# Weights in transfers of two units: 2 MB DMAs into pairs of ring places

## The chip, the cores and the metric

The kernel runs on one core of a Trainium2 chip. Its time is the device time of one execution in microseconds (us), the median of several. The profile is of one execution.

## The reference

A trunk of two layers on 256 tokens of width 2048, all in float32:

```python
for l in range(DEPTH):                                   # 2 layers
    xn = rms_norm(x, attn_norm[l])
    proj = xn @ w_in[l]                                  # 2048 x 6149, columns of three head groups
    ...                                                  # 6 differential, 5 stick-breaking, 5 forgetting heads
    mixed = jnp.concatenate([from_heads(oa), from_heads(ob), from_heads(oc)], axis=-1)
    x = x + mixed @ w_out[l]                             # 2048 x 2048
    x = x + moe_ffn(rms_norm(x, ffn_norm[l]), w_router, router_bias, w_gate[l], w_up[l], w_down[l])
```

`moe_ffn` sends each token to 2 of 16 experts; an expert is a gate, an up (2048 x 512 each) and a down matrix (512 x 2048). All 16 experts' weights are read in each layer.

## The kernel before

**Weights.** The host lays all large weights out in units of 128 partitions x 2048 float32, which is 8 KB a partition and 1.049 MB a unit. A layer has 48 units of `w_in`, 16 of `w_out` and 192 of the experts, 512 units in both layers, counted here from 0 in each layer where no layer is named. A unit is used as two halves of 1024 columns.

**The ring.** Units land in a ring. In the projections it has four places, `raw[:, 0..3]`; in the expert stage it has eight, the four further ones in the space of `proj`, which is free then. One loop on SyncE's queue, `load`, issues all of them in order, one DMA a unit. Before each it waits on `lo_ready` until the unit that had the place four (or eight) earlier has been used up.

**From the ring to TensorE.** ScalarE copies a half rounded into `wh` (`cut`, L568; in the expert stage `part_cut`, L577), VectorE subtracts that from the raw half into `wl` (L1188, L1196), and then the place's half is free. TensorE multiplies `wh` and `wl` with the high and low parts of the activations (L848 to L850 in the projections, L1001 to L1003 and L1017 to L1019 for the experts). ScalarE waits for a unit's landing (`raw_landed0` to `raw_landed7`, one semaphore a place) before its first half. `wh` and `wl` have four places (`CUT`), six in the expert stage, and a cut waits on `cut_free` for TensorE to be done with its place.

**The order on ScalarE in the projections** is one written out by hand, a step a half `n`: the cut of half `n` + 3 first, then the step's part of the attention heads, in program order:

```python
for n in range(NC // 2 - LEAD, HALVES):
    if n + LEAD < HALVES:
        cut(n + LEAD)
    during(n)
```

The first parts of `during` are outputs of heads, turned weights of heads (`turned`, L655, into `wT`), query and key copies, exponentials, and the sums of squares of a column block (`head_squares`, L681), from which VectorE makes the norms that scale queries and keys in `proj` (L1250). TensorE reads `wT` in `output` (L969, L971) and the scaled rows in `turn` (L899).

**GpSimd** has its own queue. After an early step of the attention (`dT_ready`) it copies x twice from DRAM to DRAM, 2 MB each, into the table of the experts' results (`picks`, L486). In the expert stage it gathers the tokens of an expert and scatters the results. At the stage's end it reads the table back in four transfers of 1 MB (L547), the first two when the last unit of place 5 has landed and the others at that of place 7:

```python
slot = f"raw_landed{DEEP - 3 + k}"
e.wait_ge(S[slot], t_.due(slot, 16 * NE * EXP_UNITS // DEEP))
```

The expert stage has 16 steps of an expert each. Its order of parts is `gggguuggddggdduudduudduu` (halves of gate, up and down), and eight halves of down, four units, remain for the end. There ScalarE cuts six halves, and then turns out the last up products (`up_out`, L768), which TensorE turns (L992) and multiplies by the down parts.

Of the kernel before, what the change touches and what calls it, by code (L numbers as in the profile page):

```python
# [24 lines left out]
P = 128  # L25
D, SEQ, DEPTH = 2048, 256, 2
NT = SEQ // P
# [7 lines left out]
NE, NG, F = 16, 4, D // 4  # L35
# [8 lines left out]
UNIT = 4 * COLS  # L44
HALF = UNIT // 2
PART = 2 * D * F // (P * UNIT)
IN_UNITS = WIN * D // (P * UNIT)
# [3 lines left out]
RAW = 4  # L51
DEEP = 8
# [110 lines left out]
def shape_constants():  # L163
# [26 lines left out]

FIXED = {
    "gain_landed": (16, 0), "small_landed": (32, 0), "rows_stored": (16 * NT, 0),
    "raw_landed5": (0, 2 * NE * EXP_UNITS), "raw_landed7": (0, 2 * NE * EXP_UNITS), "picks_filled": (32, 0), "picks_landed0": (0, 16 * NT), "picks_landed1": (0, 16 * NT), "last_out": (0, 4),
    "joined": (0, 4), "x_ready": (2 * NT, 0), "x_cols": (4, 4), "sq_ready": (HA + HC, 0), "gains_ready": (1, 0), "rows_squared": (2, 0),
    "rows_ready": (NT, 0), "rows_gained": (1, 0), "root_ready": (1, 0), "gain_free": (1, 0), "t_banked": (3 * NC // 2, 0), "t_hi": (3 * NC // 2, 0),
    "t_lo": (3 * NC // 2, 0), "qk_ready": (IN_UNITS // 4 - 1, 0), "f_hi": (1, 0), "f_lo": (1, 0), "f_banked": (1, 0), "f_ready": (1, 0),
# [117 lines left out]
def trunk(nc, x_in, in_units, forget_w, out_units, expert_units, norms, small_in, const_in, router_in,  # L314
          rows_dram, picks_dram, out):
    with ExitStack() as ctx:
# [62 lines left out]
        def sml(name):  # L379
# [9 lines left out]

        spare = proj[:, :, :].rearrange("p t n -> p (t n)")  # L390
        ring = [raw[:, j, :] for j in range(RAW)] + [spare[:, j * UNIT:(j + 1) * UNIT] for j in range(DEEP - RAW)]
        gathered = [spare[0:SLOTS, (4 + b) * D:(5 + b) * D] for b in range(2)]
        picked = [spare[:, 4 * D:5 * D], spare[:, 5 * D:6 * D], rows[:, 1, :], wide[:, :]]
        last_rows = rows[SLOTS:STACK, 0, :]
# [20 lines left out]
            "start_landed const_landed x_landed out_stored router_ready hi_ready lo_ready cut_free block_out "  # L415
            "xt_banked xt_hi xt_lo gate_out gate_turned up_out up_turned sigmoid act_ready act_hi act_lo "
            "out_ready out_free proj_free "
            "act_done dve_done fence").split() + [k for k in FIXED if k not in ("cut_free", "block_out", "raw_landed5", "raw_landed7")]}
        for i in range(DEEP):
            S[f"raw_landed{i}"] = sem(f"raw_landed{i}")  # L420
        for i in range(2):
            S[f"gather_landed{i}"] = sem(f"gather_landed{i}")
# [10 lines left out]
        @block.sync  # L433
        def _(e):
            late = CN["before"][0]
            e.dma_start(const[:, 0:late], const_in[:, 0:late]).then_inc(S["start_landed"], 16)
            e.dma_start(router_raw, router_in).then_inc(S["start_landed"], 16)
            for t in range(NT):
                e.dma_start(x[:, t, :], x_in[t * P:(t + 1) * P, :]).then_inc(S["x_landed"], 16)
            e.dma_start(const[:, late:CONST], const_in[:, late:CONST]).then_inc(S["const_landed"], 16)  # L440
            t_ = tally(e, counted=("lo_ready", "proj_free"))

            def load(units, at, slots=RAW, behind=RAW):
                for j in range(slots):

                    e.wait_ge(S["lo_ready"], t_.due("lo_ready", 2) + 2 * (DEEP - (behind if j < RAW else slots)))
                    e.dma_start(ring[j], units[bass.ds(at + j, 1)].rearrange("o p n -> (o p) n"))\
                        .then_inc(S[f"raw_landed{j}"], 16)

            for layer in t_.layers():  # L450
                with t_.loop(e.Fori(0, IN_UNITS // RAW)) as i:
                    load(in_units, layer * IN_UNITS + i * RAW)
                with t_.loop(e.Fori(0, OUT_UNITS // RAW)) as i:
                    load(out_units, layer * OUT_UNITS + i * RAW)
                e.wait_ge(S["proj_free"], t_.due("proj_free"))
                t_.fence()
                with t_.one_round():
                    load(expert_units, layer * (NE * EXP_UNITS), DEEP)
                    with t_.loop(e.Fori(1, NE * EXP_UNITS // DEEP)) as i:
                        load(expert_units, layer * (NE * EXP_UNITS) + i * DEEP, DEEP, DEEP)  # L460
                    t_.decide()
                    e.wait_ge(S["picks_landed1"], t_.due("picks_landed1", 16 * NT))
                    t_.fence()

            for j in range(4):
                e.wait_ge(S["x_cols"], t_.due("x_cols") + 4 * DEPTH)
                for t in range(NT):
                    c = slice(j * COLS, (j + 1) * COLS)
                    e.dma_start(out[t * P:(t + 1) * P, c], x[:, t, c]).then_inc(S["out_stored"], 16)
            e.wait_ge(S["out_stored"], 16 * 4 * NT)  # L470
# [3 lines left out]
        def _(e):  # L474
            t_ = tally(e, start={"out_ready": 1},
                       counted=("xt_banked", "out_ready", "scattered0", "scattered1"))
            for layer in t_.layers():
# [43 lines left out]
                with t_.one_round():  # L521
                    e.wait_ge(S["tables_ready"], t_.due("tables_ready"))
                    t_.fence()
                    gather(0)
                    gather(1)
                    for k in range(NE + 1):
                        if k < NE:

                            e.wait_ge(S["xt_banked"], t_.due("xt_banked", 2))
                            t_.fence()  # L530
                        if k + 2 == FIRST:
                            e.wait_ge(S["tables_ready"], t_.due("tables_ready"))
                            t_.fence()
                        if k + 2 < NE:
                            gather(k + 2)
                        if k >= 3:
                            freed(k - 3)
                        if 2 <= k < LAST + 2:
                            scatter(k - 2)
                    t_.decide()  # L540
                    for k in range(2 * NT):
                        if k % NT == 0:

                            slot = f"raw_landed{DEEP - 3 + k}"
                            e.wait_ge(S[slot], t_.due(slot, 16 * NE * EXP_UNITS // DEEP))
                            t_.fence()
                        e.dma_start(picked[k], picks_dram[k * P:(k + 1) * P, :])\  # L547
                            .then_inc(S[f"picks_landed{k // NT}"], 16)
                    for k in range(2):
                        e.wait_ge(S[f"picks_landed{k}"], t_.due(f"picks_landed{k}", 16 * NT))  # L550
                    e.wait_ge(S["out_ready"], t_.due("out_ready", NE - LAST))
# [3 lines left out]
        def _(e):  # L555
            act_ = nc.scalar.activation
            t_ = tally(e, start={"block_out": 2}, counted=(
                "cut_free", "block_out", *(f"raw_landed{j}" for j in range(DEEP)),
                "xt_banked", "gate_turned", "act_ready", "out_free", "act_done"))
            normed = [i for j in sorted(NORMED) for i in NORMED[j]]  # L560

            def cut(h, slots=RAW, first=0):

                j = (first + h // 2) % slots
                if h % 2 == 0:
                    e.wait_ge(S[f"raw_landed{j}"], t_.due(f"raw_landed{j}", 16))
                e.wait_ge(S["cut_free"], t_.due("cut_free"))
                act_(wh[:, h % CUT, :], ring[j][:, h % 2 * HALF:(h % 2 + 1) * HALF], ACT.Copy)\  # L568
                    .then_inc(S["hi_ready"], 1)

            def part_cut(h, at, first=False):

                j = (at + h // 2) % DEEP
                if h % 2 == 0:
                    e.wait_ge(S[f"raw_landed{j}"], t_.due(f"raw_landed{j}", 16))
                e.wait_ge(S["cut_free"], t_.due("cut_free"))
                act_(high[part_slot(h, first)], ring[j][:, h % 2 * HALF:(h % 2 + 1) * HALF], ACT.Copy)\  # L577
# [1263 lines left out]
```

## Time and profile before

| what | value |
|---|---|
| time, median of 3 runs | 2032.61 us (2031.21 to 2032.73) |
| the profiled execution's own time | 2025.42 us |
| its span from first to last instruction | 2023.4 us |
| TensorE busy | 1880.3 us (93%) |
| VectorE busy | 1596.6 us (79%) |
| ScalarE busy | 1434.8 us (71%) |
| DMA, mean over the span | 288 GB/s, 582.09 MB in 82861 packets |
| weight units issued by SyncE | 512 DMAs of 1024 KB |

The busy shares are means over stages of two kinds: the projections with attention (about 0 to 450 us and 1015 to 1455 us) and the experts (about 476 to 1005 us and 1480 to 2010 us). Short names in rows: PE is TensorE, DVE VectorE, ACT ScalarE, POOL GpSimd, SPq the queue of SyncE.

### The profile page before, as it was taken

Reading aid. Unit: us, or ns where it says so; the run is one execution under the profiler, and the core shown is the slowest. Engines: PE = TensorE matmul, PEld = TensorE weight load, DVE = VectorE, ACT = ScalarE, POOL = GpSimd, SP = SyncE. Lnnn points to the kernel's source line nnn. Section 1 sums busy time; section 2 is a strip of 40 time slices with the busy share of each in tenths; the row PEclk is TensorE's granted clock in tenths of the full one; section 3 lists DMA queues with packets and bytes.
Section 4 is the critical chain, followed back from the end, with each engine's and each line's share of the span. In section 5 each row is a group of like instructions: output and inputs, shape, how many; then the busy total and the mean of one; then the engine's idle time right before and its main releaser. Section 6 shows DMA issues by size and latency. Waiting matters only on the chain.

```text
span 2023.4 us, 30741 instructions
## 1 busy us (share of the span) xinstructions
PE 1880.3 (93%) x9018; PEld 1514.4 (75%) x9018; DVE 1596.6 (79%) x2290; ACT 1434.8 (71%) x2279; POOL 85.4 (4%) x86
## 2 busy tenths in 40 slices
PE   7999999997999999999899998999989999999897
PEld 6877777886777777777678777778767777777775
DVE  5567667557999999889875676765589999998897
ACT  5465665446899888889665556654469988888894
POOL 0000000001000000000000000000010000000000
PEclk9999999996999999999999999999979999999999
DMA  7644444565999999999846343445579999999996
GB/s 271 220 173 149 146 146 146 187 229 206 400 407 412 406 396 412 386 398 422 338 167 228 137 172 133 146 146 191 204 267 394 406 407 417 410 406 377 401 410 237
DMA packets 82861, 582.09 MB, mean 288 GB/s; under 512 B 11662, under 2 KB 11918, under 8 KB 13166
## 3 DMA queue, kind: packets, MB, share of 16 engines
q1 hardware_dynamic: 75600, 542.01, 68.9%
q0 software_dynamic: 7168, 38.94, 5.6%
q8 instruction: 46, 0.75, 0.2%
q14 instruction: 47, 0.39, 0.1%
HBM read 575.91 MB, written 29.36 MB: 299 GB/s over the span
## 4 chain that ended last, share of the span: by engine, by line
PE 56%; DMA 14%; DVE 10%; issue 10%; ACT 9%; ACTq 0%; DVEq 0%; SPq 0%
PE bank L848 9%; PE bank L850 9%; PE bank L849 9%; DMA raw<-in_expert_units 7%; DMA proj<-in_expert_units 7%; PE bank L1001 5%; PE bank L1003 4%; PE bank L1017 3%; PE bank L1019 3%; PE bank L1018 3%; ACT wh L577 3%; DVE wl L1196 2%; PE bank L992 2%; ACT wh L568 2%; DVE xl L1196 1%
## 5 line engine op out<-in xcount | busy, mean ns | idle before, releaser
L1188 DVE TENSOR_TENSOR wl<-raw,wh 128x1024 fp32r<-128x1024 f32 x256 | 311.4, 1223 | 266.1 <-ACT wh L568 265.8
L568 ACT ACTIVATE wh<-raw 128x1024 fp32r<-128x1024 f32 x256 | 270.0, 1058 | 333.3 <-PE bank L850 331.3
L848 PE MATMUL bank<-wh,xh 128*128 128x512 f32 x1024 | 415.1, 405 | 5.9 <-DVE xl L1234 3.7
L850 PE MATMUL bank<-wh,xl 128*128 128x512 f32 x1024 | 401.1, 392 | 0.0
L849 PE MATMUL bank<-wl,xh 128*128 128x512 f32 x1024 | 399.9, 391 | 0.0
L1196 DVE TENSOR_TENSOR wl<-raw,wh 128x1024 fp32r<-128x1024 f32 x256 | 303.0, 1221 | 36.0 <-ACT wh L577 35.3
L1196 DVE TENSOR_TENSOR wl<-proj,wh 128x1024 fp32r<-128x1024 f32 x256 | 303.0, 1221 | 25.7 <-ACT wh L577 24.5
L577 ACT ACTIVATE wh<-raw 128x1024 fp32r<-128x1024 f32 x256 | 261.1, 1052 | 57.6 <-PE bank L1019 22.4
L577 ACT ACTIVATE wh<-proj 128x1024 fp32r<-128x1024 f32 x256 | 261.8, 1052 | 45.8 <-PE bank L1019 21.8
L1001 PE MATMUL bank<-wh,xh 128*128 128x512 f32 x648 | 271.4, 419 | 4.5 <-DVE xh L1632 3.0
L1003 PE MATMUL bank<-wl,xh 128*128 128x512 f32 x648 | 263.1, 406 | 0.0
L848 PEld LDWEIGHTS bank<-wh,xh 128*128 128x128 f32 x1024 | 193.3, 189 | 50.5 <-issue 7.6
L850 PEld LDWEIGHTS bank<-wh,xl 128*128 128x128 f32 x1024 | 192.7, 188 | 42.9
L849 PEld LDWEIGHTS bank<-wl,xh 128*128 128x128 f32 x1024 | 193.4, 189 | 36.2
L1196 DVE TENSOR_TENSOR xl<-raw,xl 128x1024 fp32r<-128x1024 f32 x128 | 153.4, 1220 | 5.2 <-ACT xl L577 4.7
L1196 DVE TENSOR_TENSOR xl<-proj,xl 128x1024 fp32r<-128x1024 f32 x128 | 153.2, 1220 | 4.3 <-ACT xl L577 4.0
L1001 PEld LDWEIGHTS bank<-wh,xh 128*128 128x128 f32 x648 | 128.5, 198 | 34.9 <-DVE wl L1196 3.8
L1017 PE MATMUL bank<-wh,actT 128*128 128x512 f32 x376 | 152.1, 405 | 2.2 <-DVE actT L1649 2.2
L1001 PE MATMUL bank<-xl,xh 128*128 128x512 f32 x376 | 147.6, 393 | 2.5 <-DVE xl L1196 2.5
L1018 PE MATMUL bank<-wl,actT 128*128 128x512 f32 x376 | 148.5, 395 | 0.0
L1019 PE MATMUL bank<-wh,actT 128*128 128x512 f32 x376 | 148.5, 395 | 0.0
L1003 PEld LDWEIGHTS bank<-wl,xh 128*128 128x128 f32 x648 | 128.3, 198 | 26.4
(245 smaller groups left out, 2731.0 us busy)
## 6 DMA issues: line engine op xcount, KB each, us to landing
raw<-in_expert_units SPq DMA_DIRECT2D x192, 1024.0 KB
proj<-in_expert_units SPq DMA_DIRECT2D x192, 1024.0 KB
raw<-in_in_units SPq DMA_DIRECT2D x96, 1024.0 KB
raw<-in_out_units SPq DMA_DIRECT2D x32, 1024.0 KB
expert_rows<-rows POOLq DMA_DIRECT2D x4, 1024.0 KB, 5.1
proj<-picks POOLq DMA_DIRECT2D x4, 1024.0 KB, 7.8
x<-in_x SPq DMA_DIRECT2D x2, 1024.0 KB, 6.6
wide<-in_norms POOLq DMA_DIRECT2D x2, 1024.0 KB, 4.9
```

The costliest lines, as they stand in the source:

```text
L568: act_(wh[:, h % CUT, :], ring[j][:, h % 2 * HALF:(h % 2 + 1) * HALF], ACT.Copy)\
L577: act_(high[part_slot(h, first)], ring[j][:, h % 2 * HALF:(h % 2 + 1) * HALF], ACT.Copy)\
L848: mm(out, xh[:, at, tok], rh, start=start, stop=False)
L849: mm(out, xh[:, at, tok], rl, start=False, stop=False)
L850: return mm(out, xl[:, at, tok], rh, start=False, stop=stop)
L1001: mm(bank[m][:, :], stacked[b][:, 2 * h + c, :], high[j][:, k], start=(h + c == 0), stop=False)
L1003: last = mm(bank[m][:, :], stacked[b][:, 2 * h + c, :], low[j][:, k], start=False, stop=(h == PART - 1 and c == 1))
L1017: mm(o, actT[:, k, 0:STACK], high[j][:, r], start=(k == 0), stop=False)
L1018: mm(o, actT[:, k, 0:STACK], low[j][:, r], start=False, stop=False)
L1019: last = mm(o, actT[:, k, SLOTS:SLOTS + STACK], high[j][:, r], start=False, stop=(k == 3))
L1188: v.tensor_tensor(wl[:, h % CUT, :], ring[(first + h // 2) % slots][:, h % 2 * HALF:(h % 2 + 1) * HALF], wh[:, h % CUT, :].bitcast(F32), A ...
L1196: v.tensor_tensor(low[j], ring[(at + h // 2) % DEEP][:, h % 2 * HALF:(h % 2 + 1) * HALF], high[j].bitcast(F32), ALU.subtract).then_inc(S[" ...
```

## The change

The host swaps partitions and units of each two neighbouring units, so that a partition's rows of both, 16 KB, lie together in DRAM. `load` moves two units by one DMA of 2 MB into two neighbouring places, seen as one (`twin`). It waits until both places are free. Only the even places keep a landing semaphore, and ScalarE waits once for a pair, ahead of its first half. GpSimd's two waits at the end of the expert stage move to the semaphores of the pairs that hold places 5 and 7. All other instructions stay as they are.

```diff
-    "raw_landed5": (0, 2 * NE * EXP_UNITS), "raw_landed7": (0, 2 * NE * EXP_UNITS), ...
+    "raw_landed4": (0, 2 * NE * EXP_UNITS), "raw_landed6": (0, 2 * NE * EXP_UNITS), ...
...
+        twin = [raw[:, j:j + 2, :].rearrange("p a n -> p (a n)") for j in range(0, RAW, 2)] + \
+               [spare[:, j * UNIT:(j + 2) * UNIT] for j in range(0, DEEP - RAW, 2)]
...
-        for i in range(DEEP):
+        for i in range(0, DEEP, 2):
             S[f"raw_landed{i}"] = sem(f"raw_landed{i}")
...
             def load(units, at, slots=RAW, behind=RAW):
-                for j in range(slots):
-
-                    e.wait_ge(S["lo_ready"], t_.due("lo_ready", 2) + 2 * (DEEP - (behind if j < RAW else slots)))
-                    e.dma_start(ring[j], units[bass.ds(at + j, 1)].rearrange("o p n -> (o p) n"))\
+                for j in range(0, slots, 2):
+
+                    e.wait_ge(S["lo_ready"], t_.due("lo_ready", 4) + 2 * (DEEP - (behind if j < RAW else slots)))
+                    e.dma_start(twin[j // 2], units[bass.ds(at + j // 2, 1)].rearrange("o p n -> (o p) n"))\
                         .then_inc(S[f"raw_landed{j}"], 16)
...
                 with t_.loop(e.Fori(0, IN_UNITS // RAW)) as i:
-                    load(in_units, layer * IN_UNITS + i * RAW)
+                    load(in_units, layer * (IN_UNITS // 2) + i * (RAW // 2))
...
-                            slot = f"raw_landed{DEEP - 3 + k}"
+                            slot = f"raw_landed{DEEP - 4 + k}"
...
             def cut(h, slots=RAW, first=0):

                 j = (first + h // 2) % slots
-                if h % 2 == 0:
+                if h % 2 == 0 and j % 2 == 0:
                     e.wait_ge(S[f"raw_landed{j}"], t_.due(f"raw_landed{j}", 16))
...
             def part_cut(h, at, first=False):

                 j = (at + h // 2) % DEEP
-                if h % 2 == 0:
+                if h % 2 == 0 and j % 2 == 0:
                     e.wait_ge(S[f"raw_landed{j}"], t_.due(f"raw_landed{j}", 16))
...
+    def in_pairs(units):
+
+        units = units.reshape(-1, 2, P, UNIT)
+        return units.transpose(0, 2, 1, 3).reshape(-1, P, 2 * UNIT)
+
...
-        x.reshape(SEQ, D), by_columns(w_in[:, :, np.concatenate(columns)]).reshape(-1, P, UNIT), forget,
-        by_columns(w_out[:, head_rows]).reshape(-1, P, UNIT), experts.reshape(-1, P, UNIT),
+        x.reshape(SEQ, D), in_pairs(by_columns(w_in[:, :, np.concatenate(columns)])), forget,
+        in_pairs(by_columns(w_out[:, head_rows])), in_pairs(experts),
```

## Rows read from the trace of the kernel before

**Rows 1.** The page, busy tenths in 40 slices of the span.

```profile
PE   7999999997999999999899998999989999999897
...
DMA  7644444565999999999846343445579999999996
```

**Rows 2.** The DMA view, 505 to 989 us; queue: packets, MB, share of 16 engines.

```profile
q1 hardware_dynamic: 25482, 185.54, 94.7%
```

**Rows 3.** The timeline of SyncE's queue; start, us, line, tiles, count.

```profile
546.36 7.10 SPq L447 DMA_DIRECT2D raw<-in_expert_units  x4
...
607.50 7.10 SPq L447 DMA_DIRECT2D raw<-in_expert_units  x4
...
647.17 8.03 SPq L447 DMA_DIRECT2D raw<-in_expert_units  x4
...
954.92 8.05 SPq L447 DMA_DIRECT2D raw<-in_expert_units  x4
```

**Rows 4.** The chain of waits, its first 20 us; start, us, what.

```profile
3.62 10.61 DMA raw<-in_in_units
...
16.71 0.50 PE bank L848
```

**Rows 5.** The DMA view, 940 to 965 us (two lines), then 9.4 to 10.8 us.

```profile
DMA packets 1447, 10.54 MB, mean 421 GB/s; under 512 B 161, under 2 KB 161, under 8 KB 161
...
q1 hardware_dynamic: 1446, 10.53, 101.1%
...
q1 hardware_dynamic: 115, 0.59, 102.4%
```

**Rows 6.** The timeline of SyncE (two rows) and GpSimd around 80 us.

```profile
77.51 0.33 SPq L447 DMA_DIRECT2D raw<-in_in_units  x1
...
83.71 0.33 SPq L447 DMA_DIRECT2D raw<-in_in_units  x1
...
83.13 1.03 POOL L486 DMA_DIRECT2D picks<-in_x  x2 [80.27 <-ACT ndcT L706]
```

**Rows 7.** The DMA view, 83.71 to 100.8, 83.71 to 103.7, 1085.77 to 1105.1 us.

```profile
q1 hardware_dynamic: 201, 1.52, 27.0%
...
q1 hardware_dynamic: 362, 2.70, 37.4%
...
q1 hardware_dynamic: 330, 2.45, 33.8%
```

**Rows 8.** The timeline of ScalarE (first row) and TensorE; in brackets idle time before.

```profile
97.10 1.06 ACT L568 ACTIVATE wh<-raw 128x1024 fp32r<-128x1024 f32 x1 [1.58 <-PE bank L850]
...
100.64 0.38 PE L969 MATMUL bank<-proj,wT 128*128 128x128 f32 x2
...
110.93 0.66 PE L899 MATMUL bank<-const,proj 128*128 128x128 f32 x4 [1.25 <-DVE proj L1250]
```

**Rows 9.** The timeline of SyncE and ScalarE, near 380 us.

```profile
373.25 0.33 SPq L447 DMA_DIRECT2D raw<-in_out_units  x1
...
383.62 1.06 ACT L568 ACTIVATE wh<-raw 128x1024 fp32r<-128x1024 f32 x1 [1.66 <-PE bank L850]
```

**Rows 10.** The page, DMA issues; count, KB each, median us to landing.

```profile
x<-in_x SPq DMA_DIRECT2D x2, 1024.0 KB, 6.6
```

**Rows 11.** The timeline of SyncE, first refills of the expert stage.

```profile
476.23 0.34 SPq L447 DMA_DIRECT2D raw<-in_expert_units  x1
...
478.86 0.34 SPq L447 DMA_DIRECT2D raw<-in_expert_units  x1
```

**Rows 12.** The timeline of ScalarE (two rows) and GpSimd, end of the first expert stage.

```profile
984.29 2.01 ACT L577 ACTIVATE wh<-proj 128x1024 fp32r<-128x1024 f32 x2 [0.45 <-DMA proj<-in_expert_units]
...
986.78 1.04 ACT L577 ACTIVATE wh<-proj 128x1024 fp32r<-128x1024 f32 x1
...
984.78 1.18 POOL L547 DMA_DIRECT2D proj<-picks  x2 [19.44 <-DMA proj<-in_expert_units]
...
990.00 0.54 POOL L547 DMA_DIRECT2D rows<-picks  x1 [4.04 <-DMA proj<-in_expert_units]
```

More of the change, by code:

```diff
@@ L192 @@
     "gain_landed": (16, 0), "small_landed": (32, 0), "rows_stored": (16 * NT, 0),
-    "raw_landed5": (0, 2 * NE * EXP_UNITS), "raw_landed7": (0, 2 * NE * EXP_UNITS), "picks_filled": (32, 0), "picks_landed0": (0, 16 * NT), "picks_landed1": (0, 16 * NT), "last_out": (0, 4),
+    "raw_landed4": (0, 2 * NE * EXP_UNITS), "raw_landed6": (0, 2 * NE * EXP_UNITS), "picks_filled": (32, 0), "picks_landed0": (0, 16 * NT), "picks_landed1": (0, 16 * NT), "last_out": (0, 4),
     "joined": (0, 4), "x_ready": (2 * NT, 0), "x_cols": (4, 4), "sq_ready": (HA + HC, 0), "gains_ready": (1, 0), "rows_squared": (2, 0),
@@ L417, in trunk @@
             "out_ready out_free proj_free "
-            "act_done dve_done fence").split() + [k for k in FIXED if k not in ("cut_free", "block_out", "raw_landed5", "raw_landed7")]}
-        for i in range(DEEP):
+            "act_done dve_done fence").split() + [k for k in FIXED if k not in ("cut_free", "block_out", "raw_landed4", "raw_landed6")]}
+        for i in range(0, DEEP, 2):
             S[f"raw_landed{i}"] = sem(f"raw_landed{i}")
@@ L451, in _ @@
                 with t_.loop(e.Fori(0, IN_UNITS // RAW)) as i:
-                    load(in_units, layer * IN_UNITS + i * RAW)
+                    load(in_units, layer * (IN_UNITS // 2) + i * (RAW // 2))
                 with t_.loop(e.Fori(0, OUT_UNITS // RAW)) as i:
-                    load(out_units, layer * OUT_UNITS + i * RAW)
+                    load(out_units, layer * (OUT_UNITS // 2) + i * (RAW // 2))
                 e.wait_ge(S["proj_free"], t_.due("proj_free"))
@@ L457, in _ @@
                 with t_.one_round():
-                    load(expert_units, layer * (NE * EXP_UNITS), DEEP)
+                    load(expert_units, layer * (NE * EXP_UNITS // 2), DEEP)
                     with t_.loop(e.Fori(1, NE * EXP_UNITS // DEEP)) as i:
-                        load(expert_units, layer * (NE * EXP_UNITS) + i * DEEP, DEEP, DEEP)
+                        load(expert_units, layer * (NE * EXP_UNITS // 2) + i * (DEEP // 2), DEEP, DEEP)
                     t_.decide()
@@ L557, in _ @@
             t_ = tally(e, start={"block_out": 2}, counted=(
-                "cut_free", "block_out", *(f"raw_landed{j}" for j in range(DEEP)),
+                "cut_free", "block_out", *(f"raw_landed{j}" for j in range(0, DEEP, 2)),
                 "xt_banked", "gate_turned", "act_ready", "out_free", "act_done"))
```

## The prediction

> **What bounds the kernel now.** I read the page's slices first. The two stretches in which TensorE reads the projection weights and the two in which it works through the experts look alike on TensorE, which is nearly full in both, but not on the DMA engines: four to six tenths busy in the projections, nine or more in the experts [rows 1]. So the weights' transfers have slack in the projections and none in the experts. The DMA view of the first expert stretch, 505 to 989 us, says the same in numbers: the weight queue alone keeps 94.7% of the 16 engines' time and moves 185.54 MB, which is 177 units of 1.049 MB [rows 2]. SyncE's issues show when this becomes the limit. From 546.36 to 607.50 us it refills the ring of eight places three times, 20.4 us a round, paced by the computation that frees the places; from 647.17 to 954.92 us 14 rounds take 307.75 us, 22.0 us each [rows 3]. After about 640 us the stretch is DMA bound, by 8%. The ring of eight hid this until it had drained.
>
> In the projections I then looked for units whose wait has no slack, because a pair can be issued only when its second place is free and is usable only when its second unit has landed. Two places came out: the first load of all, and a copy by GpSimd in the middle of each projection stage.
>
> **The change, part by part.** Work is the same on TensorE, VectorE and ScalarE. SyncE issues 256 DMAs for 512; its issues end no wait, so that is worth nothing. What moves is when bytes are asked for, when they count as landed, and how many pieces carry them.
>
> *First load.* Unit 0 is issued at 3.62 us, lands 10.61 us later, and the chain runs from it through ScalarE's and VectorE's halves to the first projection matmul at 16.71 us [rows 4]. Pair 0 lands when unit 1 would. A queue that moves 421 GB/s without a rest (940 to 965 us, [rows 5]) needs 2.49 us a unit; with the pair's own small saving (below) 2.4 us are lost, all on the path. Bounds 2.0 and 3.0.
>
> *The copy.* Today unit 14 of the layer is issued at 77.51 us and unit 15 at 83.71 us; GpSimd starts two 2 MB copies of x into the table of picks at 83.13 us [rows 6]. So unit 14 goes ahead of the copy and only unit 15 meets it. The pair will be issued at 83.71, both units behind the copy's first packets. What 2.10 MB cost there the trace shows, because units 16 and 17 queue behind 15: counted from 83.71 us, the weight queue had started 1.52 MB by 100.8 us and 2.70 MB by 103.7 us [rows 7]; by straight interpolation 2.10 MB at 102.2, and the engines are not evenly loaded, so I take 103.0 us for the landing. ScalarE takes unit 14 at 97.10 us [rows 8]: 6.0 us late. ScalarE's instructions are in order, and queued behind this cut are the weights of the first head (wT), which TensorE reads at 100.64 us, and the squares from which VectorE makes what TensorE awaits at 110.93 us, where it already idles for 1.25 us [rows 8]. So TensorE stands at the first and again at the second, 6.0 us in all, and nothing later gives it back, since all that follows in the stage is timed by TensorE. The second layer repeats it: 2.45 MB from 1085.77 to 1105.1 us [rows 7]. Two times 6.0 us. Bounds: 0 if the pair got through as if alone, 9 if it also waited out a third unit.
>
> *Elsewhere in the projections.* The tightest other pair is 54 and 55: issue at 373.25 us, ScalarE's need at 383.62 us [rows 9]. The two 1 MB loads of x, issued together, land a median of 6.6 us after issue [rows 10]; with a unit of 2.49 us more that is 9.1 us, inside the 10.4 there are. Cost nothing, and 2 us if a load that runs beside it takes that cover.
>
> *Rate.* Two windows in which the queue never rests give two equations in time per MB and time per packet. 940 to 965 us: 25 us x 16 x 1.011 = 404.4 engine-us for 10.53 MB in 1446 packets; 9.4 to 10.8 us, constants with shorter rows: 1.4 x 16 x 1.024 = 22.94 engine-us for 0.59 MB in 115 packets [rows 5]. Scaling the first to 0.59 MB gives 22.66 us and 81 packets; 0.28 us are left for 34 more packets, 8.2 ns each. In the first window one packet in nine is under 512 B, the transfer's increment, so a unit is 9 packets an engine, 8 rows and the increment; two units are 18 today and a pair will be 9, 74 ns less a pair, 0.037 us a unit. Over 177 units a layer, the second layer taken alike, 13.1 us. The 0.59 is rounded, by up to 0.19 us in 0.28, so the price a packet lies between 3 and 14 ns and the gain between 4 and 22 us; 0 if the rows of 16 KB are cut in two again.
>
> The Trainium skill, page "DMA: Bandwidth & Descriptors", section "Why small descriptors are slow", gives about 3 cycles a packet beside one for each 32 bytes. By that figure 8 KB rows cost 259 cycles and half of the 3 is saved, 0.58%, an estimate of 5 us in place of 13, and the forecast would be 8 us later. The rows make the saving 1.5% and no row shows a cycle by itself; I keep the rows.
>
> *Start of the expert stage.* Refills begin with the first freed place, at 476.23 us; a pair waits for the second, 478.86 us [rows 11]. The queue is not yet full then, so part of the 2.6 us is lost for a stage that is bound by it. Bounds 0 and 2.6, taken 1.0, twice 2.0.
>
> *End of the expert stage.* The last four units are cut as they land: ScalarE waits for the DMA at 984.29 us (unit 253) and cuts unit 254 at 986.78, and what follows, turning the up products, waits behind that cut. GpSimd, released by the landings of 253 and 255, goes on at 984.78 and 990.00 us [rows 12]: 255 comes 5.22 us after 253, so 2.7 after 254. After the change 254 counts as landed with 255. Twice 2.7 is 5.4 us; bounds 4 and 6.
>
> *Sum.* 2.4 + 12.0 + 2.0 + 5.4 - 13.1 = 8.7 us. The profiled execution took 2025.4 us (span 2023.4), so 2034.1 us. Its own time is 7.2 us under the median shown, 2032.61; on that scale the forecast is 2041.3 us, 0.43% slower.
>
> **Rivals.** *The transfer carries a fixed cost, and halving the transfers frees the expert stage* (faster). Then the 22.0 us rounds fall to the 20.4 of the computation: 14 rounds give 22 us in the first layer, 45 in both, less the 21.8 of costs above: 2032.6 - 23 = 2009. It decides from 21.8 us over 354 units, 0.062 us a unit, 2.5% of the present 2.49. Against it: with up to eight transfers in the queue, units pass at 421 GB/s [rows 5], and a fixed cost of size would show as gaps there. The Trainium skill, same page, section "Anatomy of one DMA — SWDGE (gpsimd) path", gives 2.0 us and bytes/436e3 a transfer; paid in sequence that would be 4.4 us a unit against the 2.49 of the trace, so for loads in a queue the trace contradicts it. Chance 0.08.
>
> *The pair is not held up by the copy*, because the weights' doubled packets get a larger share beside it or because TensorE finds other work: 12.0 less, 2029.3 us, within 0.2%. For it: the projections have DMA slack on average. Against: the same bytes must pass the same engines. Chance 0.14.
>
> *The rate does not rise* (rows cut up again, or the time lies with the memory): 13.1 more, 2054.4 us. Chance 0.20.
>
> *Bursts*: pairs land every 5 us and the computation, with six halves of buffer, idles between them where single units kept it fed, beyond what the DMA bound asks. One unit, 2.49 us, lost every third round in both layers is some 25 us: 2066 us. Against it: the queue stays full and DMA, not computation, sets the pace. Chance 0.08.
>
> **How the numbers follow.** The forecast has 0.50, with a range of its own from 2035 to 2047 us by the bounds of the rate and the copy. The rivals have 0.08, 0.14, 0.20 and 0.08. A measurement of this kernel tells about 0.2% from no change, 4 us: faster is below 2028.5, slower above 2036.7. Faster: the first rival and a third of the second, 0.13. Same: the rest of the second and the forecast's low edge, 0.15. Slower: 0.72. The range must hold eight in ten: it takes the forecast, the second rival and the third, 2028 to 2056 us.
>
> **What would show it.** In the first projection a wait of ScalarE for the DMA of 5 to 7 us near 99 us, the same near 1101 (shifted by what was lost before), and TensorE idle twice behind it. First projection matmul near 19.1 us. Weight queue packets roughly halved at the same bytes, and near 427 GB/s where it never rests, for 421. Rounds of the expert stage near 21.7 us. Wrong would be: no such wait, packets still of 8 KB, or rounds at 20.4 us.

## The result, and the profile after

The changed kernel takes 2054.1 us, the median of four runs (2052.69 to 2060.29); the kernel before, run beside it, 2032.67 us (2031.21 to 2034.30). The ratio is 1.0111, 95% interval 1.0089 to 1.0133: 21.4 us slower, where 8.7 were forecast. The time lies in the stated range, 12.8 us above the forecast.

The profiled execution of after is the longest of its four (2060.29 us, span 2058.5); that of before (2025.42 us) lies under all the runs beside it. So the spans of the two profiles differ by 35.1 us, 13.7 more than the medians, and that much is spread between runs. I therefore read the profile by places, and take sums from the runs.

The page of after, the lines that answer to [rows 1] and the DMA queues:

```profile
PE   7989999997999999889899999999979999999897
...
DMA  6534434355999999999846343434659999999995
...
DMA packets 45996, 582.06 MB, mean 283 GB/s; under 512 B 7567, under 2 KB 7823, under 8 KB 9071
...
q1 hardware_dynamic: 38736, 542.00, 66.4%
```

The change does what it says: 45996 packets where the page of before has 82861, at the same bytes. The picture by slices is the old one: the expert stages are still the ones in which the DMA engines are full.

*First load.* The chain of waits, its first 20 us, beside [rows 4]:

```profile
3.62 12.97 DMA raw<-in_in_units
...
19.07 0.80 PE bank L850
```

The load takes 12.97 us for 10.61 and the first projection matmul starts at 19.07 us for 16.71: 2.36 us.

*The copy.* The timelines of SyncE, GpSimd, ScalarE (one row for each layer) and TensorE around the copy, and then the DMA view from the pair's issue to its landing (q0 is GpSimd's queue, q1 that of the weights). Beside [rows 6 to 8]; lines of the code are two higher than before.

```profile
87.90 0.33 SPq L449 DMA_DIRECT2D raw<-in_in_units  x1
...
87.32 1.03 POOL L488 DMA_DIRECT2D picks<-in_x  x2 [84.46 <-ACT ndcT L708]
...
107.56 1.06 ACT L570 ACTIVATE wh<-raw 128x1024 fp32r<-128x1024 f32 x1 [7.86 <-DMA raw<-in_in_units]
...
1130.15 1.06 ACT L570 ACTIVATE wh<-raw 128x1024 fp32r<-128x1024 f32 x1 [7.62 <-DMA raw<-in_in_units]
...
109.05 0.79 PE L971 MATMUL bank<-proj,wT 128*128 128x128 f32 x2 [4.06 <-ACT wT L657]
...
121.37 0.66 PE L901 MATMUL bank<-const,proj 128*128 128x128 f32 x4 [0.29 <-DVE proj L1252]
...
1143.97 0.66 PE L901 MATMUL bank<-const,proj 128*128 128x128 f32 x4 [1.58 <-DVE proj L1252]
```

```profile
q0 software_dynamic: 96, 4.19, 59.1%
q1 hardware_dynamic: 183, 2.74, 38.0%
```

The pair is issued 0.6 us after the copy and lands 19.56 us later, while the copy's 4.19 MB hold 59.1% of the engines. ScalarE waits 7.86 and 7.62 us for the DMA where it waited for TensorE before, and TensorE stands 4.06 us for the weights wT behind that cut. Near the end of that idle stretch its granted clock falls to 0.50, the 1.2 GHz level, and later comes back. The second stop comes too: the scaled rows are read at 121.37 us, 10.4 us later than before, of which 4.2 us had been lost ahead of the copy. TensorE idles only 0.29 us there, since it worked at the lower clock for half of the time between the two stops; in layer 2 it idles 1.58 us. The view by windows:

```profile
core 0: us, PE busy (x) PEld busy (x) DVE busy (x) ACT busy (x) POOL busy (x), PEclk, DMA share, GB/s
92.00:104.98 12.98, 12.98 (x62) 10.47 (x60) 7.79 (x15) 6.76 (x14) 0.00 (x0) 1.00 0.85 302
108.44:115.27 6.83, 6.22 (x18) 5.16 (x19) 1.22 (x1) 6.77 (x32) 0.00 (x0) 0.50 0.37 156
115.28:139.10 23.82, 21.61 (x104) 16.95 (x102) 17.85 (x39) 13.10 (x24) 0.00 (x0) 1.00 0.30 104
```

*The rate.* The DMA view of a stretch between two interruptions, 650.5 to 660.5 us, beside [rows 5]; then of the landings of units 95 to 251 of the first layer, 571.63 to 1000.57 us, with its scatters and gathers (count, median us from issue to landing):

```profile
DMA packets 295, 4.28 MB, mean 428 GB/s; under 512 B 34, under 2 KB 34, under 8 KB 34
...
DMA packets 13238, 171.87 MB, mean 401 GB/s; under 512 B 2317, under 2 KB 2317, under 8 KB 2317
...
picks<-rows,put_at POOLq DMA_INDIRECT x13, 8.2
proj<-expert_rows,tok_at POOLq DMA_INDIRECT x11, 11.7
```

Undisturbed, the queue moves 428 GB/s where it moved 421, as forecast. Over the 156 units it moves 401, and the kernel before 405 in its own stretch (552.05 to 979.29 us, 173.17 MB); in the second layer it is 404 and 405. Scatters took a median of 6.8 us and gathers 8.6 in the kernel before; now 8.2 and 11.7 (second layer: 6.8 and 8.9, now 8.2 and 10.2).

*End of the stage.* ScalarE and GpSimd, beside [rows 12]:

```profile
1007.47 1.99 ACT L579 ACTIVATE wh<-proj 128x1024 fp32r<-128x1024 f32 x2
1009.37 0.67 ACT L783 ACTIVATE rows<-bank,qkT 64x512 f32<-64x512 f32 x1
1010.75 1.06 ACT L579 ACTIVATE wh<-proj 128x1024 fp32r<-128x1024 f32 x1 [0.72 <-DMA proj<-in_expert_units]
...
1011.21 0.53 POOL L549 DMA_DIRECT2D rows<-picks  x1 [3.99 <-DMA proj<-in_expert_units]
```

Unit 254 is now cut when 255 has landed.

Where the profile of after lost its 35.1 us, as the difference of VectorE's end of the same half, after minus before, and in the expert stages of the landing of the same unit (the last of its 16 increments in the trace):

| stretch | layer 1 | layer 2 |
|---|---|---|
| up to the first half of unit 0 | 2.4 | 0.0 |
| to the end of unit 13 | 1.8 | 0.0 |
| units 14 and 15 (the copy) | 6.2 | 6.0 |
| rest of the projections, and the experts to unit 80 | 6.2 | -0.7 |
| from there to the landing of unit 95 | 2.9 | 1.5 |
| units 96 to 255, landings | 1.6 | -0.7 |
| from the last landing to the next layer or the end | 3.8 | 4.0 |

### The profile page after: what moved, and what is told of

It reads as the page before. It is cut to its first block, busy times and chain, and to the rows that moved or that the text cites. A ratio compares the mean times of both kernels' runs of the same rounds, so it can differ in the third digit from the quotient of the medians.

```text
span 2058.5 us, 29462 instructions
## 1 busy us (share of the span) xinstructions
PE 1899.2 (92%) x9018; PEld 1525.6 (74%) x9018; DVE 1598.0 (78%) x2290; ACT 1433.7 (70%) x2279; POOL 84.5 (4%) x86
## 2 busy tenths in 40 slices
DMA packets 45996, 582.06 MB, mean 283 GB/s; under 512 B 7567, under 2 KB 7823, under 8 KB 9071
## 4 chain that ended last, share of the span: by engine, by line
PE 52%; DMA 18%; ACT 10%; DVE 10%; issue 10%; ACTq 0%; DVEq 0%; SPq 0%
DMA raw<-in_expert_units 9%; PE bank L850 9%; PE bank L852 8%; PE bank L851 8%; DMA proj<-in_expert_units 7%; PE bank L1003 4%; PE bank L1005 4%; ACT wh L579 3%; PE bank L1019 3%; PE bank L1021 3%; PE bank L1020 3%; DMA raw<-in_in_units 3%; DVE wl L1198 2%; PE bank L994 2%; ACT wh L570 2%
## 5 line engine op out<-in xcount | busy, mean ns | idle before, releaser
L850 PE MATMUL bank<-wh,xh 128*128 128x512 f32 x1024 | 420.3, 410 | 8.3 <-DVE wl L1190 4.6
L852 PE MATMUL bank<-wh,xl 128*128 128x512 f32 x1024 | 405.5, 396 | 0.0
L851 PE MATMUL bank<-wl,xh 128*128 128x512 f32 x1024 | 404.6, 395 | 0.0
L1003 PE MATMUL bank<-wh,xh 128*128 128x512 f32 x648 | 275.1, 425 | 4.5 <-DVE xh L1634 3.0
L1005 PE MATMUL bank<-wl,xh 128*128 128x512 f32 x648 | 267.3, 413 | 0.0
L850 PEld LDWEIGHTS bank<-wh,xh 128*128 128x128 f32 x1024 | 196.3, 192 | 54.4 <-DVE wl L1190 10.4
L851 PEld LDWEIGHTS bank<-wl,xh 128*128 128x128 f32 x1024 | 196.5, 192 | 37.2
L1003 PEld LDWEIGHTS bank<-wh,xh 128*128 128x128 f32 x648 | 130.4, 201 | 35.9 <-DVE wl L1198 3.8
L1005 PEld LDWEIGHTS bank<-wl,xh 128*128 128x128 f32 x648 | 130.3, 201 | 27.2
```

The source lines that it names most:

```text
L850: mm(out, xh[:, at, tok], rh, start=start, stop=False)
L851: mm(out, xh[:, at, tok], rl, start=False, stop=False)
L852: return mm(out, xl[:, at, tok], rh, start=False, stop=stop)
L1003: mm(bank[m][:, :], stacked[b][:, 2 * h + c, :], high[j][:, k], start=(h + c == 0), stop=False)
L1005: last = mm(bank[m][:, :], stacked[b][:, 2 * h + c, :], low[j][:, k], start=False, stop=(h == PART - 1 and c == 1))
```

## The experiments

Each was compared with the kernel before in five rounds, except the streams, which ran once each. A figure behind ± is worked out from the intervals of the two ratios compared.

### The copy in short rows

```diff
-e.dma_start(picks_dram[k * SEQ:(k + 1) * SEQ, :], x_in).then_inc(S["picks_filled"], 16)
+for c in (slice(0, D // 2), slice(D // 2, D)):
+    e.dma_start(picks_dram[k * SEQ:(k + 1) * SEQ, c], x_in[:, c]).then_inc(S["picks_filled"], 16)
```

> The changed kernel, with GpSimd's copy of x into picks cut into two column halves, so that it goes in rows of 4 KB instead of one stretch after the other of 64 KB; the bytes are the same. Theory A (in the changed kernel the long packets of this copy hold up pair 14/15 of each layer, issued at 87.90 and landed at 107.46 us, and ScalarE idles 7.86 us in layer 1 and 7.62 us in layer 2 before the cut): the pair lands within some 8 to 12 us, the idle time before these two cuts falls to under 2 us each, and the time falls by 12 to 16 us against the changed kernel, more if TensorE's clock no longer drops at 108 us. Rival (the pair is late because 2 MB take that long beside any copy of 4 MB): the pair still lands about 19 us after its issue and the time stays within 3 us.

Measured: 2043.42 us, ratio 1.0050 (1.0032 to 1.0067), against 1.0111 before the edit: 12 us (± 6). The timelines of GpSimd, SyncE and ScalarE, and the DMA view from 87.12 us to the cut:

```profile
87.12 2.24 POOL L489 DMA_DIRECT2D picks<-in_x  x4 [84.26 <-ACT ndcT L710]
...
87.70 0.33 SPq L449 DMA_DIRECT2D raw<-in_in_units  x1
...
101.11 1.06 ACT L572 ACTIVATE wh<-raw 128x1024 fp32r<-128x1024 f32 x1 [1.61 <-PE bank L854]
```

```profile
q0 software_dynamic: 466, 1.84, 49.9%
q1 hardware_dynamic: 144, 2.10, 40.5%
```

The pair lands 12.25 us after issue; by the cut the copy has moved only 1.84 MB. ScalarE waits for TensorE again, as before the change, and the difference to before stays at 4.0 us from unit 4 to unit 80, where in after it had risen to 16.7. The next pair now meets the rest of the copy and is awaited 3.42 and 3.54 us (cuts at 115.94 and 1122.21 us), but the difference does not move there by 0.1 us. The edit also stretches GpSimd's issues, from 1.03 to 2.24 us. That is not what helps: once all are issued, from 89.4 to 99.95 us, the weights move 2.10 MB beside 1.50 MB of the copy; in after, from 89.6 to 99.95 us, 0.79 beside 3.02. Theory A holds: it was the place of the 2 MB beside the long packets of this copy.

### The first pair of all in two transfers

```diff
+e.dma_start(ring[j], in_units[0, :, j * UNIT:(j + 1) * UNIT])   # j = 0, 1, a semaphore each
...
```

> The changed kernel, with the first pair of layer 1 alone loaded as two transfers of 1 MB with a semaphore each; all other pairs stay. Theory A (the first cut waits for 2 MB instead of 1 MB, 16.59 instead of 14.23 us, and this puts off the full clock of TensorE from 15.03 to 23.11 us): unit 0 lands at about 14.2 us, the first projection matmul starts at about 16.7 us, and the time falls by 2.4 us, or by some 4 us if the clock rises as early as in the kernel before. Rival (what is lost at the start is given back by the stage behind it): no change within 1 us.

Measured: 2052.18 us, ratio 1.0090 (1.0072 to 1.0108); the step from 1.0111 is not told apart from none. Its chain of waits shows the step itself:

```profile
3.37 10.81 DMA raw<-in_in_units
...
16.66 0.79 PE bank L863
```

The first halves end 0.05 us from where they did before the change (2.36 us later in after), and 1.34 against 4.20 us later by unit 4. So 2.4 to 2.9 us, by the trace alone. The full clock begins at 19.71 us here, at 23.11 in after, at 15.03 in before, but at 22.44 in the kernel below with pairs in the middle alone, whose first load is the old one and which loses some 2.5 us by unit 4 all the same. So the 1.8 us that after loses by unit 13 beyond the first half are put down to the spread between runs, not to the pair.

### Transfers of 2 MB in rows of 8 KB

```diff
-e.dma_start(twin[j // 2], units[bass.ds(at + j // 2, 1)].rearrange("o p n -> (o p) n"))
+e.dma_start(twin[j // 2].rearrange("p (a n) -> p a n", a=2), units[bass.ds(at + j, 2)].rearrange("a p n -> p a n"))
...
```

> The changed kernel, with transfers of 2 MB as there, but the weights in DRAM in units as in the kernel before, so that each transfer moves two rows of 8 KB per partition instead of one of 16 KB. Theory A (the prediction: a packet saved is worth 8.2 ns, which is 0.037 us a unit over 354 units): the gain of 13 us is taken away, about +13 us against the changed kernel. Rival B (the longer packets gave nothing in sum, because what they save in streaming they lose beside the gathers and scatters, whose packets then wait behind 0.61 us instead of 0.31 us): within 5 us of the changed kernel, and the spacing of pairs without gathers goes from 4.89 to about 4.96 us, with shorter interruptions by gathers.

Measured: 2057.86 us, ratio 1.0120 (1.0097 to 1.0143), the same as with rows of 16 KB (2 us more, ± 6). The 13 us of theory A are not there: theory B. The same two DMA views (649 to 659 us, and 570.54 to 998.05 us) of this kernel:

```profile
DMA packets 548, 4.23 MB, mean 423 GB/s; under 512 B 32, under 2 KB 32, under 8 KB 32
...
DMA packets 23290, 171.86 MB, mean 402 GB/s; under 512 B 2314, under 2 KB 2314, under 8 KB 2314
...
picks<-rows,put_at POOLq DMA_INDIRECT x13, 6.7
proj<-expert_rows,tok_at POOLq DMA_INDIRECT x11, 9.4
```

Undisturbed, 423 GB/s for 428; over the stage, 402 for 401. What the two rates hide, by landings from unit 95 to unit 251 (156 units, 78 spacings of two units). The undisturbed spacing is the median of the shorter half of the 78; the excess is the stretch less 78 of them. It lies beside gathers and scatters: of before's 39.7 and 35.4 us, 39.0 and 34.7 are in spacings with packets of GpSimd's queue in them or up to 3 us ahead of them, and of after's 47.4 and 40.5, 46.6 and 39.7.

| rows | profiles | stretch, layer 1 and 2, us | undisturbed spacing, us | excess, us |
|---|---|---|---|---|
| 8 KB, 1 MB (before) | 1 | 427.3 and 422.8 | 4.97 | 39.7 and 35.4 |
| 8 KB, 2 MB | 1 | 427.5 and 422.6 | 4.96 | 40.4 and 35.6 |
| 16 KB, 2 MB (after) | 1 | 428.9 and 422.2 | 4.89 | 47.4 and 40.5 |
| 16 KB, 2 MB (mean of all) | 7 | 426.5 and 423.8 | 4.89 | 44.9 and 42.2 |

Rows of 16 KB save 0.074 us on each of 78 spacings, 5.8 us a stage, and the excess grows by 4.9 and 6.7 us. The sum is nothing, to within some 2 us a layer: the seven stretches run from 424.3 to 428.9 and from 422.2 to 426.2 us, and the other rows have one profile each. The size of a transfer by itself changes neither number.

### Pairs in the expert stages alone

```diff
+def load_units(units, at):
+    for j in range(RAW):
+        e.wait_ge(S["lo_ready"], t_.due("lo_ready", 2) + 2 * (DEEP - RAW))
+        e.dma_start(ring[j], units[bass.ds(at + j, 1)].rearrange("o p n -> (o p) n")).then_inc(S[f"raw_landed{j}"], 16)
...
```

> The changed kernel with pairs in the expert stages alone; the projections load single units of 1 MB and 8 KB per partition, each with its own semaphore, as in the kernel before. By the prediction's terms the expert stages give 13.1 x 256/354 x 2 layers' share (256 units a layer; some -12 us) and lose 2.0 at their start and 5.4 at their end: about 5 us faster than the kernel before. Theory B, from the profile of the changed kernel (landings of the expert stages came 5.8 us later in layer 1 and 0.4 us earlier in layer 2 against their start, and the tail lost 2.7 us each): about 5 to 11 us slower than the kernel before, and 10 to 16 us faster than the changed kernel, because both stalls at the copy and the late first unit are gone.

Measured: 2044.07 us, ratio 1.0055 (1.0036 to 1.0074), 11 us slower than before: theory B. The prediction's own terms for these stages are 13.1 - 2.0 - 5.4, 5.7 us faster (the factor 256/354 x 2 in the expectation does not give its 12 us), so its account of the expert stage is wrong by some 17 us. The profile follows that of before within 0.1 us up to unit 64, and the first refill is issued 2.3 us later [rows 11]:

```profile
478.54 0.34 SPq L456 DMA_DIRECT2D raw<-in_expert_units  x1
```

Then layer 1 loses 2.9 us up to the landing of unit 95, gains 1.4 from there to unit 255, and loses 2.6 from the last landing to the next layer; layer 2 loses 0.9, 3.1 and 4.1.

### The last pair of each expert stage in two transfers

```diff
+if j >= slots - single:      # units 254 and 255, a semaphore each
+    e.dma_start(ring[j + k], units[bass.ds(at + j // 2, 1), :, k * UNIT:(k + 1) * UNIT].rearrange("o p n -> (o p) n"))
...
```

> The changed kernel, with the last pair of each expert stage (units 254 and 255) loaded as two transfers of 1 MB, each with its own semaphore; all else stays. Theory A (the cut of unit 254 waits for 255 in each layer, 2.7 us each by the landings of the changed kernel against its VectorE ends): unit 254 lands about 2.5 us ahead of 255 and the time falls by about 5 us against the changed kernel. Rival (the end of the stage is set by the last landing, whatever came before): within 2 us.

Measured: 2055.52 us, ratio 1.0121 (1.0107 to 1.0136): no gain (2 us more, ± 5), the rival's figure, though not for its reason. ScalarE at the end of the first stage:

```profile
1000.78 2.01 ACT L586 ACTIVATE xl<-proj 128x1024 fp32r<-128x1024 f32 x2 [0.64 <-DMA proj<-in_expert_units]
1002.70 2.08 ACT L586 ACTIVATE wh<-proj 128x1024 fp32r<-128x1024 f32 x2
...
1005.25 1.04 ACT L586 ACTIVATE wh<-proj 128x1024 fp32r<-128x1024 f32 x1
```

Unit 254 lands at 1003.09 us and 255 at 1005.89. But 252 and 253 are still a pair, landed at 1000.68, and their halves keep ScalarE until 1005.25. So the cut of 254 comes 0.74 us ahead of where a pair would have put it (1005.99), not 2.5. The delay is that of each pair the consumer waits for, here 252 and 253 too; parting the last alone did not take it back.

### All three edits

The edits of the first two and of the last experiment together.

> The changed kernel with all three edits: the copy of x in rows of 4 KB, the first pair of layer 1 in two transfers, the last pair of each expert stage in two transfers. If the three losses add up as singly measured or foreseen (12 us for the copy, 2 to 4 for the first pair, 5 for the last), the time is 18 to 21 us under the changed kernel, within 3 us of the kernel before, and what is left of the loss is the later start of the expert stages (3 us a layer) against the little that the rate gives. Rival, the prediction's rate term (13 us gained in the expert stages): about 8 to 13 us faster than the kernel before.

Measured: 2036.92 us, ratio 1.0032 (1.0019 to 1.0044), 6.5 us slower than before and 16 (± 5) under the changed kernel. Foreseen were 18 to 21 under it and at most 3 from the kernel before; the last pair had 5 us in that sum, and by the trace above (0.74 us a stage) it gives 1.5. The prediction's rate term, by which it would be 8 to 13 us faster than before, is excluded.

### Pairs in the middle of the expert stages

```diff
+load_halves(expert_units, at, behind=RAW)                     # units 64 to 71, one by one
+for i in range(1, 3):
+    load_halves(expert_units, at + i * (DEEP // 2))           # 72 to 87
 with t_.loop(e.Fori(3, NE * EXP_UNITS // DEEP - 1)) as i:
     load(expert_units, at + i * (DEEP // 2), DEEP, DEEP)      # pairs
...
+load_halves(expert_units, at + NE * EXP_UNITS // 2 - DEEP // 2, DEEP - 2)   # 254 and 255
...
```

> Pairs in the middle of the expert stages alone, units 88 to 253 of each layer: the projections, the first 24 units and the last two units of each expert stage go as single units. Theory B (the expert stage with pairs loses some 3 us at its start, where the queue still runs dry and a pair is issued only when its second place is free, 2 to 3 us at its end, and gains in its middle only 1 to 2 us a layer, because the 5.8 us saved in streaming go back in longer interruptions by gathers and scatters): within 4 us of the kernel before, some 11 us faster than with pairs in the whole expert stage. Rival, the prediction's rate term undiminished: 12 us faster than the kernel before.

Measured: 2035.97 us, ratio 1.0025 (1.0009 to 1.0042): 5 us slower than before, 6 us (± 5) faster than pairs in the whole stage, for 11 foreseen. Half of theory B's edges came back, not all. By its trace, landings run 1.0 and 0.9 us late up to unit 87, but 3.1 and 1.7 by unit 95, where the pairs have begun: the change from units to pairs costs 2.1 and 0.8 us here too, at unit 88, where, made at unit 64, it cost 2.9 and 0.9 us by unit 95. No form with pairs was faster than the kernel before.

### The stream by itself

The computation is left out. SyncE has only this loop left; GpSimd gathers and scatters as the units land, 28 rows each time (14 to 64 rows in the kernel).

```diff
+for u in range(0, ALL, STEP):                 # STEP = 1 or 2
+    j = u % DEEP
+    if u >= DEEP:
+        e.wait_ge(S[f"raw_landed{j}"], 16 * (u // DEEP))
+    e.dma_start(raw[:, j:j + STEP, :].rearrange("p a n -> p (a n)"), expert_units[u // STEP]).then_inc(S[f"raw_landed{j}"], 16)
...
```

> No computation at all: of the kernel before only the stream of expert weights is left (the first 384 units as transfers of 1 MB in rows of 8 KB into a ring of eight places, each reissued as soon as the place's own transfer has landed), 96 units alone, then 288 units beside a gather and a scatter of 28 rows of 8 KB each, both once in 12 units; the output is a copy of x. It measures the disputed price by itself. Expected in any theory: 2.48 us a unit in the first part, as in the expert stage between interruptions; in the second part about 2.5 us more for each 12 units (39.7 and 35.4 us of excess over 156 units there).

> The same stream as transfers of 2 MB in rows of 16 KB into four pairs of places. Theory B (a packet of 16 KB saves in streaming, and costs as much again when gathers and scatters share the queues): 2.445 us a unit in the first part, 0.037 us or 1.5% less than with rows of 8 KB; in the second part about 0.45 us more excess for each 12 units than there, so that the whole second part takes as long as with 8 KB, within 0.3%. Rival (the expert stage as a whole is paced by something else than the queues, so that a saving there shows nowhere): the excess for each 12 units is the same as with 8 KB and the second part, too, is 1.5% shorter.

The DMA views, first of rows of 8 KB from the landing of the 16th to that of the 96th unit (alone, 63.96 to 263.56 us) and from the 108th to the 380th (295.52 to 1021.59 us, with scatters and gathers):

```profile
DMA packets 11555, 84.18 MB, mean 422 GB/s; under 512 B 1280, under 2 KB 1280, under 8 KB 1280
...
DMA packets 42893, 296.39 MB, mean 408 GB/s; under 512 B 6716, under 2 KB 6716, under 8 KB 6716
...
proj<-expert_rows,tok_at POOLq DMA_INDIRECT x23, 7.7
picks<-rows,tok_at POOLq DMA_INDIRECT x23, 6.7
```

and of rows of 16 KB (64.08 to 260.06 and 291.71 to 1009.10 us):

```profile
DMA packets 5762, 83.92 MB, mean 428 GB/s; under 512 B 640, under 2 KB 640, under 8 KB 640
...
DMA packets 23249, 296.54 MB, mean 413 GB/s; under 512 B 4520, under 2 KB 4520, under 8 KB 4520
...
proj<-expert_rows,tok_at POOLq DMA_INDIRECT x23, 9.1
picks<-rows,tok_at POOLq DMA_INDIRECT x22, 8.0
```

Alone, a unit goes from 2.495 to 2.450 us, 1.8%. Beside gathers and scatters it goes from 2.669 to 2.637 (units 108 to 380), 1.2%; the excess in 12 units rises from 2.09 to 2.25 us. So here the longer rows do lengthen gathers and scatters, by 1.4 and 1.3 us each, but two thirds of the saving stay. Theory B is right in kind, but in this stream it takes back a third of the saving and not all of it.

### The stream with less under way

```diff
-    if u >= DEEP:
-        e.wait_ge(S[f"raw_landed{j}"], 16 * (u // DEEP))
+    back = u - DEPTHS[u // PART_UNITS]
+    if back >= 0:
+        e.wait_ge(S[f"raw_landed{back % DEEP}"], 16 * (back // DEEP + 1))
```

> The stream without computation again, transfers of 1 MB in rows of 8 KB, in four stretches of 144 units with 8, 6, 5 and 4 MB under way (a transfer is issued when the one that many units back has landed); in each stretch 36 units alone, then 108 beside a gather and a scatter once in 12 units; the output is a copy of x. With 8 MB under way the excess was 2.09 us for 12 units, in the expert stages of the kernel before 2.9 (37.6 us in 156 units), where 13 to 14 us from issue to landing are 5 to 6 units. Theory C (the excess grows when less is under way, because engines that have no gather packet run dry before the slower ones let the next transfer be issued): near 2.1 with 8, 2.5 to 3 with 6 and 5, more with 4. Rival (the depth does not matter): 2.1 in all.

> The same with transfers of 2 MB in rows of 16 KB, three stretches with 8, 6 and 4 MB under way (four, three, two pairs). With 8 the excess was 2.25 us for 12 units; in the expert stages with pairs it is 3.35 (43.6 us in 156 units), where 12 to 13 us from issue to landing are about 5 units. Theory C: near 2.25 with 8, over 3 with 6 or 4, so that the saving of 0.037 us a unit (0.45 us in 12 units) is gone at the depth of the expert stage though it is there at 8. Rival (depth does not matter): 2.25 in all, and the saving stays at 1.2% beside gathers; then what takes it in the expert stage stays open.

> The same with transfers of 2 MB, but rows of 8 KB. It parts the size of a transfer from the length of its rows: if the excess at 6 and 4 MB under way is that of the 1 MB transfers, the rows of 16 KB are what makes interruptions longer; if it is that of the 2 MB transfers in rows of 16 KB, the size of the transfers is. By the expert stage with 2 MB transfers of 8 KB rows (40.4 and 35.6 us in 156 units, as with single units) the first.

| us a unit, alone / beside gathers | 8 MB | 6 MB | 5 MB | 4 MB |
|---|---|---|---|---|
| 1 MB, rows of 8 KB | 2.486 / 2.656 | 2.486 / 2.668 | 2.516 / 2.652 | 2.514 / 2.658 |
| 2 MB, rows of 8 KB | 2.485 / 2.667 | 2.485 / 2.653 | | 2.486 / 2.651 |
| 2 MB, rows of 16 KB | 2.448 / 2.648 | 2.447 / 2.638 | | 2.446 / 2.636 |

The depth does nothing beside gathers: theory C falls. Nor does the size of a transfer. The rows of 16 KB save 0.038 us a unit alone and, means of all depths, 2.658 less 2.641 = 0.017 beside gathers, less than half of it. So in the stream 0.017 to 0.032 us a unit remain (this run and the one before), 3 to 5 us in 156 units; in the expert stage, against the mean of the two kernels with rows of 8 KB, 0.8 us were gained in one layer and 1.1 lost in the other. What takes these last 3 to 5 us a stage stays open: computation beside the stream, or transfers asked for by consumption instead of by landing, were not tried apart. The number of rows gathered and scattered does not explain it: GpSimd's queue moves more in the first layer's stretch (7.05 MB) than in the second's (6.16), and the excess grew less there.

## Where the prediction held and where it missed

The direction and the stated range held; the forecast of 8.7 us did not, nor did its own narrower range of 2035 to 2047 us. Of the five terms of the sum one failed, the rate; the start of the expert stage came out larger than its term.

*First load*, 2.4 us: 2.36 in the profile, and gone with the two transfers. Right.

*The copy*, 12.0 us: the pair was put at 103.0 us on the clock of before, with the 4.2 us already lost at 107.2; it landed at 107.46. The loss by unit 15 was 6.2 and 6.0 us, in two stops as foreseen (4.2 and 4.0 us by the first), and the copy in short rows gave back 12 us by the runs. Place, mechanism and size held. The clock's fall behind the stall [the windows above] was not foreseen; it is inside the 6.2 us, in place of an idle second stop. The further loss in layer 1 (6.2 us after unit 15) comes for the most part in steps of some 1.6 us at short stretches at half clock. Whether the stall brings these is not shown. Behind the copy of layer 1 the four profiles with this stall have 4, 4, 4 and 2 of them up to 450 us, besides the one at the stall, the five without it 1, 1, 1, 2 and 2; but in layer 2 the kernel with pairs in the experts alone, without the stall, has four (at 0.50 from 1134.62, 1247.25, 1264.32 and 1363.31 us), as many as after.

*Elsewhere in the projections*, 0: no further wait of ScalarE for a projection pair moved the difference. The projections as a whole cost 1.0111 - 1.0055, 11 us, for 14.4 in the sum; the interval of that difference is some 6 us either way. Right within that.

*Rate*, -13.1 us: the step that failed. The price of a packet was right where it was read: 0.037 us a unit forecast, 0.037 in the kernel's undisturbed spacings, 0.038 and 0.045 in the stream. The Trainium skill, page "DMA: Bandwidth & Descriptors", section "Why small descriptors are slow", led by its figure to an estimate of 0.58%, and the streams show 1.5 to 1.8%, so the measurement decides for the rows there. What failed is that a price taken between interruptions [rows 5] was laid on all 177 units of a layer, gathers and scatters included. Over the landings of units 95 to 251 the two layers together gained nothing (-0.8 and +1.1 us) where 11.5 were forecast, because the gathers and scatters beside the longer rows cost 4.9 and 6.7 us more. The shorter rounds that were to show the saving did not come: by the same landings eight units took 22.0 us in layer 1 and 21.7 in layer 2, for 21.9 and 21.7 before. With nothing in place of the 13.1 the sum would have been 21.8 us, against 21.4 measured; that it comes so near is partly luck, as the projections measure 3 us less and the starts and ends of the expert stages 1 to 5 more than their terms.

*Start of the expert stage*, 1.0 us each: 2.9 and 0.9 us up to unit 95 in the kernel with pairs there alone, 2.9 and 1.5 in after, 2.9 and 0.2 with the copy in short rows. In the first layer the bound of 2.6 [rows 11] was nearer than the value taken, in the second the value.

*End of the expert stage*, 2.7 us each: 2.6 and 4.1, and 3.8 and 4.0 in after; 2.6 and 2.7 with the copy in short rows. That the last unit but one waits for the last is right; that this belongs to the last pair is not, since parting it gave back 0.74 us: the pair ahead of it, awaited too, had put its first unit late, and the cuts carried that on.

*The rivals.* The third, a rate that does not rise, gave 2054.4 us; the time is 2054.1. Its figure came out, its reason not: the packets are of 16 KB and the undisturbed rate rose; what did not rise is the rate with gathers and scatters in it. The first rival, a fixed cost a transfer, is excluded: at rows of 8 KB, 1 MB and 2 MB transfers take 2.486 and 2.485 us a unit. The Trainium skill, same page, section "Anatomy of one DMA — SWDGE (gpsimd) path", has 2.0 us fixed in each transfer issued by GpSimd. The stream shows that nothing of that size is paid one after another by loads in SyncE's queue. Of the bursts' 25 us nothing of that size showed, and the copy did hold the pair up.

## What to carry to other kernels

Before two transfers are made one, list each place where a consumer waits for the first of them and each long transfer that may stand ahead of the second; here a first place cost 2.4 us, the start of an expert stage 0.2 to 2.9, its end 2.6 to 4.1, and the place that shares the engines with a copy in long packets 6 us. A rate is to be priced over the whole stretch that it bounds, interruptions included: what a longer packet saves alone, the short transfers beside it may pay back. And where the order of two DMAs is close, as with GpSimd's copy here, shorter rows in the one that is not urgent gave back 12 us.

## What the hardware showed beside that

- Two copies from DRAM to DRAM in packets of 64 KB hold a load of 2.10 MB for 19.56 us; the same 4.19 MB in rows of 4 KB let it through in 12.25 us.
- Eleven gathers of 26 to 64 rows of 8 KB took a median of 8.6 us beside rows of 8 KB and 11.7 beside rows of 16 KB in the first expert stage (8.9 and 10.2 in the second); 28 rows in the stream 7.7 and 9.1.
- A packet of 8 KB keeps its engine 0.31 us, one of 16 KB 0.61, and one of 64 KB of the copy 2.9 (medians in the traces of before and after).
- With 4 MB under way the queue streams as fast as with 8 MB in transfers of 2 MB; in transfers of 1 MB it loses 1.1% (2.486 to 2.514 us a unit), which is not to be seen beside gathers.
